# Smaller weight casts, a first layer cast directly into SBUF, and a batched closing root in an eight-core encoder kernel

**Trace summary.** One profiled execution on the slowest core, in us unless ns is written; L12 is line 12 of the kernel. 1 busy time (PEld: TensorE's weight loads), 2 busy tenths in 40 slices (PEclk: granted clock), 3 DMA queues, 4 the chain that ended last, 5 costly groups with the idle time before them and its releaser, 6 DMA issues.

```text
span 4780.3 us, 61255 instructions; the slowest of 8 cores (4730.3 to 4780.3 us)
## 1 busy us (share of the span) xinstructions
PE 3304.3 (69%) x17968; PEld 1553.5 (32%) x17968; DVE 1956.4 (41%) x4892; ACT 1417.1 (30%) x2403; POOL 375.1 (8%) x264
## 2 busy tenths in 40 slices
PE   0359585858778685959478387395593959686878
PEld 0124242323333242424234143142241424242433
DVE  0234343434343343434235344254243545455552
ACT  0122222222312131322144243152342525252521
POOL 0000010101010101010100100001001010101010
PEclk9979797979888897979789699698796989898999
DMA  9764656565574748374874574854755535444533
GB/s 116 158 115 150 149 146 145 147 143 149 147 164 131 161 130 176 115 174 125 173 159 149 119 171 121 125 194 119 132 165 123 179 121 177 126 163 128 165 105 128
DMA packets 244948, 691.33 MB, mean 145 GB/s; under 512 B 76434, under 2 KB 110482, under 8 KB 241812
## 3 DMA queue, kind: packets, MB, share of 16 engines
q1 hardware_dynamic: 241108, 595.12, 41.0%
q0 software_dynamic: 3520, 92.28, 16.7%
HBM read 722.87 MB, written 140.59 MB: 181 GB/s over the span
## 4 chain that ended last, share of the span: by engine, by line
PE 51%; DMA 20%; DVE 11%; issue 8%; ACT 4%; another core or an unknown queue 3%; DVEq 1%; POOL 1%; SPq 0%; ACTq 0%; POOLq 0%
PE PS L633 31%; PE PS L660 14%; DMA h<-h_kept 8%; DMA mslot<-w_half 4%; DMA h<-x 3%; PE PS L747 3%; DVE stat L891 2%; DMA v_kept<-U 2%; PE PS L762 2%; ACT junk L773 2%; PE PS L668 2%; ACT hs L809 1%; DVE stat L996 1%; DVE stat L892 1%
## 5 line engine op out<-in xcount | busy, mean ns | idle before, releaser
L633 PE MATMUL PS<-hnM,mslot 128*128 128x512 bf16 x4608 | 1130.6, 396 | 85.1 <-DVE tmpM L1004 59.7
L660 PE MATMUL PS<-mslot,hidT 128*128 128x512 bf16 x4608 | 1081.6, 389 | 48.2 <-DMA mslot<-w_half 48.2
L668 PE MATMUL PS<-identb,hs 128*128 128x128 bf16 x1184 | 108.4, 246 | 1030.5 <-ACT hs L809 1029.3
L633 PEld LDWEIGHTS PS<-hnM,mslot 128*128 128x128 bf16 x4608 | 455.8, 101 | 638.8 <-issue 183.3
L660 PEld LDWEIGHTS PS<-mslot,hidT 128*128 128x128 bf16 x4608 | 452.2, 100 | 572.8 <-issue 97.4
L1039 DVE TENSOR_TENSOR U<-PS,U 128x512 f32<-128x512 f32 (+3 forms) x1024 | 450.3, 484 | 339.3 <-PE PS L747 261.1
L832 ACT ACTIVATE rtmp<-PS 128x512 bf16<-128x512 f32 x576 | 342.0, 594 | 651.6 <-PE PS L633 485.6
L876 ACT ACTIVATE U<-U 128x512 bf16<-128x512 f32 x640 | 400.1, 631 | 432.4 <-DVE U L1039 392.7
L985 DVE TENSOR_TENSOR hidT<-rtmp 128x512 bf16<-128x512 bf16 x576 | 257.2, 449 | 639.6 <-ACT rtmp L832 629.7
L597 POOL TENSOR_TENSOR h<-h,pnt 128x1024 f32<-128x1024 f32 x72 | 169.0, 2348 | 3657.3 <-DVE pnt L979 3657.3
L633 PE MATMUL PS<-xslot,actT 128*128 128x512 bf16 x1472 | 359.7, 402 | 119.5 <-DVE pnt L979 101.7
(11 more groups left out here) (57 smaller groups left out, 2218.0 us busy)
## 6 DMA issues: line engine op xcount, KB each, us to landing
mslot<-w_half SPq DMA_DIRECT2D x576, 512.0 KB, 4.4
xslot<-w_half SPq DMA_DIRECT2D x224, 512.0 KB, 5.2
w_half<-w POOLq DMA_DIRECT2D x44, 2048.0 KB, 26.4
U<-rb SPq DMA_DIRECT2D x64, 640.0 KB, 5.7
h_kept<-h SPq DMA_DIRECT2D x56, 512.0 KB, 4.1
h<-h_kept SPq DMA_DIRECT2D x56, 512.0 KB, 7.2
U<-v_kept SPq DMA_DIRECT2D x128, 130.0 KB, 5.3
U<-k_kept SPq DMA_DIRECT2D x96, 128.0 KB, 3.9
```

The lines of the kernel that those rows point to most:

```text
L633: i = pe.matmul(out, lhsT=lhs(kc), rhs=rhs(kc), start=(kc == 0), stop=(kc == 7))
L660: i = pe.matmul(bank(b), lhsT=hidT[:, j, tcol(t)], rhs=w[:, jj % 4, :], start=(j == 0), stop=(j == 31))
L668: i = pe.transpose(out=bankT(b)[:, fc, :], in_=hs[HSN[ph, k, t] % NHS][:, tcol(fc)], identity=ident[:, :])
```

**Old kernel.**

| | before |
|---|---|
| time, median | 4786.18 us |
| time of the profiled execution | 4781.81 us |
| span of the profiled core | 4780.3 us |
| PE busy | 3304.3 us (69%) |
| DVE busy | 1956.4 us (41%) |
| ACT busy | 1417.1 us (30%) |
| POOL busy | 375.1 us (8%) |
| granted TensorE clock, mean of the core | 0.877 |
| shares of the chain that ended last | PE 51%, DMA 20%, DVE 11%, issue 8%, ACT 4% |

**Task.**

```python
def reference(...):                      # x: (4, 4096, 1024) float32
    h = x
    for layer in range(4):
        g = norm_g[layer]
        if layer < 2:                    # w_in 1024x2048, w_s 8x128x128, w_out 1024x1024
            m = gmlp_spatial_gating(rms_norm(h, g[0]), ...)
        else:
            if layer == 2:
                k_band, v_band, valid = shared_kv_band(h, kv_norm_g, w_k, w_v)
            m = chunk_band_attention(rms_norm(h, g[0]), w_q, rel, w_o, k_band, v_band, valid)
        h = h + rms_norm(m, g[1])
        f = square(relu(rms_norm(h, g[2]) @ w_up)) @ w_down     # 1024x4096, 4096x1024
        h = h + rms_norm(f, g[3])
    return h

def gmlp_spatial_gating(h, w_in, ln_g, ln_b, w_s, b_s, w_out):
    u, v = split(gelu(h @ w_in), 2)
    v = layer_norm(v, ln_g, ln_b)        # then, per 128-row block and channel group:
    gate = masked(w_s) @ v + b_s         # 128x128 matrices
    return (u * gate) @ w_out
```

**Patch.** Casts are now of one slab (512 KB of bf16) each. Those of layers 1 to 3 are spread over phases 1 to 12, and GpSimd issues each one after the MLP piece ahead of it in the plan. The 44 slabs of layer 0 are cast by GpSimd's queue from DRAM directly into their ring slots for item 0 and stored to DRAM as bf16 from there, for the other four items. The spatial weights and biases are cast by the same queue into SBUF, without passing through `pnt` and ScalarE. The closing norm computes its inverse root once for the four row blocks instead of once for each, and alternates between two temporaries. In each phase the mixer starts at place 10 instead of 4 (2 instead of 1 in phase 0), and the store and reload of `h` come a little later in the order. The stores of K and V stand one piece later in SyncE's order.

```diff
+CASTS = [44, 44, 58, 72, 88, 99, 110, 122, 133, 145, 152, 159, 167, 176]
...
 def closing_steps(k):
-    out = []
+    out = [(0.1, ("frs", k))]
     for t in range(4):
-        at = 0.1 + 1.0 * t
-        out += [(at, ("fin", k, t)), (at + 0.3, ("fadd", k, t)), (at + 1.6, ("sth", k, t))]
-        if k + 2 < len(ITEMS) and k != 8:
-            out.append((at + 3.2, ("ldh", k + 2, t)))
...
+        at = 0.3 + 1.0 * t
+        out += [(at, ("fin", k, t)), (at + 0.3, ("fadd", k, t)), (at + 2.0, ("sth", k, t))]
+        if k + 2 < len(ITEMS):
+            out.append((at + 4.2, ("ldh", HALO if k == 8 else k + 2, t)))
...
 def cast_steps(slot):
...
+    own = range(CASTS[slot], CASTS[slot + 1]) if slot + 1 < len(CASTS) else range(0)
+    return [(0.5 + 63 * (i + 0.5) / len(own), ("cast", n)) for i, n in enumerate(own)]
...
-    raw = [("start",)] + [("cast", b) for b in range(4)] + [("ldh", 0, t) for t in range(4)]
+    raw = [("start",)] + [("ldh", 0, t) for t in range(4)]
...
-        if k == 0:
-            steps += [(0.5 + i, ("cast", 8 + i)) for i in range(3)]
         if k + 1 < len(ITEMS):
-            steps += spread(mixer_steps(k + 1), 4.0 if k else 1.0, 63.5)
+            steps += spread(mixer_steps(k + 1), 10.0 if k else 2.0, 63.5)
...
-        if step == ("gate", 0, 0):
+        if step == ("u", 0, 4):
             plan += [("mld", n) for n in range(MRING)]
+        plan += early.get(at, [])
...
         @block.sync
...
+                if kind == "mst":
+                    n = step[1]
+                    sp.wait_ge(*in_slot("m", n))
+                    sp.dma_start(out=wb_d[slab_number("m", n)], in_=mslot[n % MRING][:, :]).then_inc(m_kept[n % MRING], 16)
...
         @block.gpsimd
...
+                if kind in ("up", "down"):
+                    piece = (p_up if kind == "up" else p_down), step[1:]
+                if kind == "mld" and step[1] < direct["m"]:
+                    n = step[1]
+                    if n >= MRING:
+                        pool.wait_ge(*mslot_used(n - MRING))
+                        pool.wait_ge(m_kept[n % MRING], 16 * (n // MRING))
+                    pool.dma_start(out=mslot[n % MRING][:, :], in_=w_d[slab_number("m", n)]).then_inc(m_cast[n % MRING], 16)
...
+                if kind == "ws":
...
+                    pool.dma_start(out=wsT[:, :, :], in_=wsT_d[l].rearrange("p (g i) -> p g i", g=8)).then_inc(m_ws, 16)
+                    pool.dma_start(out=bsz[0:1, :], in_=bs_d[l:l + 1, :]).then_inc(m_bs, 16)
                 if kind == "cast":
-                    b = step[1]
-                    if b >= 4:
-                        pool.wait_ge(c_w[b - 4], 16)
-                    pool.dma_start(out=wb_d[4 * b:4 * b + 4].rearrange("s p n -> (s p) n"),
-                                   in_=w_d[4 * b:4 * b + 4].rearrange("s p n -> (s p) n")).then_inc(c_w[b], 16)
+                    n = step[1]
+                    pool.wait_ge(*piece[0].at(*piece[1]))
+                    pool.dma_start(out=wb_d[n], in_=w_d[n]).then_inc(c_w[n // 4], 16)
...
         @block.vector
...
+                if kind == "frs":
+                    k = step[1]
+                    dve.wait_ge(*a_sq.at("fin", k, 1, 3))
...
                 if kind == "fin":
                     _, k, t = step
-                    c = cols("fin", t)
-                    dve.wait_ge(*a_sq.at("fin", k, 1, t))
-                    step_on(dve.tensor_tensor(out=c[:, 12:13], in0=c[:, 0:1], in1=c[:, 1:2], op=ALU.add))
-                    rsqrt(c[:, 12:13], 1.0 / 1024, RMS_EPS, c, 1, "fin", k, t)
...
+                    r = stat[:, 204 + t:205 + t]
+                    tmp = (tmpM if t % 2 == 0 else pnt)[:, 0:512]
```

More of the change, by code:

```diff
@@ L139, in value_steps @@
 def value_steps(k):
-    return [(("vv", k, s, t), 0.4) for s in range(2) for t in range(4)]
+    x = []
+    for s in range(2):
+        for t in range(4):
+            x.append((("vv", k, s, t), 0.4))
+            if s or t:
+                x.append((("stv", k, (4 * s + t - 1) // 4, (t - 1) % 4), 0.0))
+    return x + [(("stv", k, 1, 3), 0.0)]
 def halo_steps():
@@ L147, in halo_steps @@
     x += value_steps(k)
-    return x + [(("k", k, p), 0.5) for p in range(8)]
+    for p in range(8):
+        x += [(("k", k, p), 0.5)] + ([(("stk", k, p - 1), 0.0)] if p else [])
+    return x + [(("stk", k, 7), 0.0)]
 def attention_steps(k):
@@ L161, in attention_steps @@
     x += [(("S", k, 0), 0.3), (("S", k, 1), 0.3)]
+    if l == 2:
+        x.append((("stk", k, 0), 0.0))
     for n in range(80):
@@ L172, in attention_steps @@
             x.append((("N", k, n // 5), 0.1))
+        if l == 2 and n % 10 == 4 and p < 7:
+            x.append((("stk", k, p + 1), 0.0))
         if n % 10 == 9 and p < 6:
@@ L210, in cast_steps @@
 def cast_steps(slot):
[L212 to L223, removed]
+    own = range(CASTS[slot], CASTS[slot + 1]) if slot + 1 < len(CASTS) else range(0)
+    return [(0.5 + 63 * (i + 0.5) / len(own), ("cast", n)) for i, n in enumerate(own)]
 def build_plan():
-    raw = [("start",)] + [("cast", b) for b in range(4)] + [("ldh", 0, t) for t in range(4)]
+    raw = [("start",)] + [("ldh", 0, t) for t in range(4)]
     first = [s for s, _ in mixer_steps(0)]
     opening = []
-    b = 4
-    for i, s in enumerate(first):
+    for s in first:
         opening.append(s)
-        if s[0] == "v" and s[3] in (1, 3) and b < 8:
-            opening.append(("cast", b))
-            b += 1
         if s[0] == "ev" and s[1] == "x":
@@ L266, in build_plan @@
     plan = []
-    opened = False
+    early = {}
+    for (ring, k, place), n in begun.items():
+        if k == 0:
+            early.setdefault(next(i for i, st in enumerate(raw) if slabs_of(st)[:2] == (ring, k) and place in slabs_of(st)[2]), []).append((ring + "st", n))
     for at, step in enumerate(raw):
-        if step[0] == "sq" and not opened:
+        if step[0] == "start":
             plan += [("xld", n) for n in range(XRING)]
-            opened = True
-        if step == ("gate", 0, 0):
+        if step == ("u", 0, 4):
             plan += [("mld", n) for n in range(MRING)]
+        plan += early.get(at, [])
         plan.append(step)
@@ L411, in mark @@
             return Mark(sem(name), tables.setdefault(name, {}))
-        c_w = [sem(f"cast{b}") for b in range(len(SLABS) // 4)]
+        c_w = {b: sem(f"cast{b}") for b in range(11, len(SLABS) // 4)}
         m_slot = [sem(f"mslot_in{i}") for i in range(MRING)]
         x_slot = [sem(f"xslot_in{i}") for i in range(XRING)]
+        m_kept = [sem(f"mslot_out{i}") for i in range(MRING)]
+        x_kept = [sem(f"xslot_out{i}") for i in range(XRING)]
+        m_cast = [sem(f"mslot_cast{i}") for i in range(MRING)]
+        x_cast = [sem(f"xslot_cast{i}") for i in range(XRING)]
         h_in = [[sem(f"h{b}_{t}_in") for t in range(4)] for b in range(2)]
@@ L446, in emit, with mslot_used, xslot_used, slab_number @@
         first_of = {0: 0, 5: 1, 10: 2, 14: 3}
+        def mslot_used(n):
+            k, place = USES["m"][n]
+            if place < 16:
+                return p_up.at(k, 2 * place + 1)
+            return p_down.at(k, (place - 16) // 8, (place - 16) % 8 // 2, 3)
+        def xslot_used(n):
+            k, place = USES["x"][n]
+            name, i = mixer_slabs(k)[place]
+            if name in ("v", "vv"):
+                return (p_v if name == "v" else p_vv).at(k, i // 2, 3)
+            if name == "o":
+                return p_out.at(k, 3)
+            return {"u": p_u, "q": p_q, "k": p_k}[name].at(k, 2 * i + 1)
+        def slab_number(ring, n):
+            k, place = USES[ring][n]
+            return SLABS[(where(k)[0], "m", place) if ring == "m" else (where(k)[0],) + mixer_slabs(k)[place]]
+        direct = {ring: sum(1 for k, _ in USES[ring] if k == 0) for ring in "mx"}
+        def in_slot(ring, n):
+            size = MRING if ring == "m" else XRING
+            if n < direct[ring]:
+                return (m_cast if ring == "m" else x_cast)[n % size], 16 * (n // size + 1)
+            cast = len(range(n % size, direct[ring], size))
+            return (m_slot if ring == "m" else x_slot)[n % size], 16 * (n // size + 1 - cast)
         @block.sync
         def _(sp):
-            m_n = x_n = 0
             stores = [[0] * 4, [0] * 4]
@@ L480, in _ @@
                     stores[b][t] += 1
-                if kind == "mld":
+                if kind == "mld" and step[1] >= direct["m"]:
                     n = step[1]
                     k, place = USES["m"][n]
[L484 to L491, removed]
+                    s = slab_number("m", n)
+                    sp.wait_ge(*mslot_used(n - MRING))
+                    if n - MRING < direct["m"]:
+                        sp.wait_ge(m_kept[n % MRING], 16 * ((n - MRING) // MRING + 1))
+                    if k == 1:
+                        sp.wait_ge(m_kept[place % MRING], 16 * (place // MRING + 1))
@@ L496, in _ @@
+                if kind == "xld" and step[1] >= direct["x"]:
                     n = step[1]
```

(97 more changed lines are left out.)

9 lines of the change are left out of this document (2 added, 7 removed).

**After the run.** The edit saved 12.5% of the run time.

The kernel after takes 4186.05 us (median of 11 runs, lowest 4178.18), the kernel before 4792.43 us in the same session; the ratio is 0.8747, 95% interval 0.8726 to 0.8767. Against the 4786.18 us that the prediction started from, that is 600 us less. Ratios leave out the executions in which one die ran at a lower clock; medians do not.

The account below looks back on a forecast made before the run. TensorE sets the pace (69% busy), but the change acts on its waits: 4786 - 170 (opening) - 500 (recurring stall) - 50 (last layer) - 30 (closing norm and clock) = 4036. Predicted 4040 us, range 3920 to 4200.

Parts of the forecast that it names:

- opening: Up to the end of phase 0: TensorE starts near 25 us instead of 183.8, layer 0 follows the casts; saves about 170 us.
- recurring stall: Once per phase, TensorE waits before its transposes for the late last residual block; 500 of 647 us saved.
- last layer: Its three phases without casts, where the longest wait for the residual block is 22.8 us; 50 us saved.
- closing norm: One inverse root instead of four per phase, together with less time at the low clock; about 30 us saved.
- the stream of 44 casts and stores: Layer 0: 44 direct casts at 4.5 us plus 44 stores at 1.65 are 270 us, which layer 0 follows.
- The 1.65 us a store: Layer 0's stores: time the other traffic takes per 512 KB, by share of the span.
- layer 0's new stores: Stores of layer 0's cast slabs: said to cost nothing later.
- The rival of casts that take 20 us each whatever their size: 512 KB casts take about 20 us: layer 0 880 us, cast phases 220 to 320, ending near 5060; slower: 0.01.

**Why the prediction was right in direction and 146 us too low.**

The forecast was 4040 us with a range of 3920 to 4200; measured were 4186 us, inside the range near its edge. It summed 170 us for the opening, 500 for a recurring stall at the reload of the residual block, 50 for the last layer and 30 for the closing norm: 750 us, where 600 came. (A phase is the MLP of one of 18 items, each one layer on one tile; phase 0 is the first.) That the time still fell inside the range owes something to luck: the largest term, the recurring stall, rested in part on reasons that did not hold.

**The main cause of the gain is the wait that GpSimd now makes before each cast, not the size of the casts.** In the kernel before GpSimd ran ahead of the plan and queued two 2 MB casts 1 us before the third of the four reloads of `h`; ScalarE then stood idle for 44.1 us, and TensorE behind it. With each cast of the kernel before made to wait for the MLP piece that stands ahead of it in the plan, and still 2 MB, it took 4375.5 us (ratio 0.9115, interval 0.8815 to 0.9416), TensorE's wait for the normalized blocks in phases 1 to 8 fell from 347 to 71 us, and the slowest core's span by 374 of the 597 us that the whole change saves. With casts of 512 KB that wait it took 4403.9 us, no less. The kernel after without the wait went back to a ratio of 0.9234, some 233 us more than with it, and that wait to 310 us.

- *Opening, 170 us forecast, 131 measured (475 to 344 us at the end of phase 0).* That TensorE would start early was right: 30.5 us instead of 183.8. The step that failed is the pace: I took the stream of 44 casts and stores, 270 us, as what binds layer 0, and put the end of phase 0 near 300 us. It was not the stream: in all of phase 0 and ahead of it TensorE waited 5.8 us for MLP casts, but 37.9 us at 107.8 us for one output slab that GpSimd had queued behind six MLP casts. With the six queued later that wait was 14.9 us, phase 0 began at 145.0 instead of 169.6 us and ended at 315.7 instead of 344.0. Which part of the change starts TensorE early, the casts directly into SBUF, their size or the spatial weights' own way, is open, as no run undid one of them; nor is the price of layer 0's new stores, put at nothing, measured alone. (The 1.65 us a store in that sum should be 1.73: 41.0% of 4780.3 us over 595.12 MB, for 0.524 MB. It moves the 270 us by 3.)
- *Recurring stall, 500 of 647 us.* This term was too large: in the same stretch, phases 1 to 12, the wait for the normalized blocks fell by 357 us, from 647 to 290. Smaller waits made up part of it, and the stretch became 407 us shorter (1822 + 1329 less 1506 + 1238), the closing norm and the less time at the low clock included. The reason was wrong in part. I credited smaller and spread casts together with the mixer's start at place 10 of 64 instead of 4. With the old places the kernel after had the same ratio, 0.8745 against 0.8747, and the small casts that wait did no better than the large ones; the moment of issue did it. And spreading over the whole phase puts some casts back on the reload. The landing of the reloads in phases 1 to 8 (shortest, median, longest), before and then after:

```profile
DMA to landing us min/median/max: 4.0/8.9/45.3
...
DMA to landing us min/median/max: 5.0/15.1/23.4
```

The wait that remains, 166.9 us, is more than twice the 70.9 us of the kernel before with its three 2 MB casts a phase behind the reload. The reload that lands late is also the third of the four, not the last as the prediction has it.
- *Last layer, 50 us forecast, 11 measured.* This step failed. It took the 22.8 us wait at the reload as removable by a later start. The wait did go down to 12.0 us at most, and its sum from 104.9 to 72.3 us, but the mixer was squeezed into fewer places: in phase 14 the up half (the first 32 pieces of the MLP) shrank by 16.0 us and the down half grew by 12.5.
- *Closing norm, 30 us forecast with the clock.* The term was too small if anything: one root and a second temporary gave 38 us by the profiled cores and 84 us by the ratios. The lowest times of two kernels on one chip, 4224.28 us with the old closing norm and 4146.72 with the new one and the later MLP casts, differ by 78 us; less the 22 to 28 us of the latter, 50 to 56 are left, an estimate.
- *The rival of casts that take 20 us each whatever their size* did not occur: a 512 KB cast took 8.2 us to land in the median, a 2 MB one 26.4.

In the kernel before, the casts moved 26 KB a packet (92.28 MB in 3520) and the other dynamic queue 2.5 KB (595.12 MB in 241108), and the reload issued at 730.9 us, 1 us behind two casts, landed only after 43.7 us. The Trainium skill, page "DMA: Bandwidth & Descriptors", section "Queues, rings and completion order", says that each DMA engine takes turns between the rings it has work for, a packet at a time. The late reload fits that rule, if the packets that the profile counts are those of the rule. It would then also favour smaller packets (8.5 KB each after, 92.81 MB in 10912), and the runs show little of that: small casts in a bunch still left 310 of 347 us of waiting.

The granted clock was 0.53 between 730 and 780 us before, where TensorE worked 3.8 of 50 us, so it stood mostly at 1.2 GHz and not at 2.4:

```profile
730.00:780.00 50.00, 3.84 (x17) 1.82 (x16) 3.81 (x19) 5.86 (x11) 0.85 (x2) 0.53 0.90 136
```

The page "TensorE: Matmul & The Clock Gate" of the Trainium skill, section "Part 1: The HAM clock gate", says that the clock has only these two levels and that how busy the array has been sets it. The trace agrees with the second: the clock was low where the array stood idle. In phases 1 to 8 after, with shorter stalls, the granted clock was 0.95 instead of 0.87, and the same matmuls took 38 us less busy time.

**What to carry to other kernels.**

A place in a plan is not a time: an engine that waits for nothing there runs ahead and issues its background transfers in a bunch, so tie each one to an event of the engine that sets the pace, and look in the issuing engine's timeline for when it really left. Before cutting a background transfer into pieces, move it off the latency-critical one; here the move gave most of the gain, and with the move made the smaller size gave none. When a start is moved later to hide a wait, count what the same work costs in the shorter stretch that is left.

**What was not expected of the hardware.**

In the kernel before, two 2 MB casts in flight held a 512 KB load back for 43.7 us, about as long as the slower of the two took to land (42.8 us), where such a reload took 4.0 us at best in phases 1 to 8. Direct casts into SBUF took long when several were queued together: in the kernel after, the 512 KB casts of MLP slabs took 10.8 us to land in the median, the DRAM-to-DRAM ones 8.2 us; but the six queued from 67.8 us on took 14.6 to 31.0 us, and the one issued at 76.35 us behind them, which TensorE waited for, 31.1 us.
